# Feed-forward part of a two-block kernel on eight cores: activations as the stationary operand, 512 weight columns moving, the last 32 tokens in plain fp32

## The chip, the cores and the metric

The kernel runs on one Trainium2 chip, on all 8 of its cores, each with its own program input and no exchange between them. TensorE (PE) multiplies, with a weight load (PEld) before each product; VectorE (DVE), ScalarE (ACT) and GpSimd (POOL) work beside it; SyncE (SP) issues most DMAs. The metric is device microseconds of the slowest core. Each core computes 32 of the 256 output tokens. For these it needs a window of the 160 last tokens before its end in the first block's feed-forward part, so that part is computed eight times over in overlapping windows, and every core reads all weights.

## The reference, cut to what matters

Two transformer blocks follow each other, with d = 2048 and a sequence of 256. The part that is changed is the feed-forward part of the first:

```python
h = h + mixed @ w_out[l]
u = rms_norm(h, norm2_g[l])
gate, up = jnp.split(u @ w_gate_up[l], 2, axis=-1)     # w_gate_up: 2048 x 11264
h = h + (jax.nn.silu(gate) * up) @ w_down[l]           # w_down: 5632 x 2048
```

Before it stand the first block's attention and RWKV mixing, after it the final norm and a second block (convolution, windowed attention, expert lookup with gathered rows), whose first product is with `w_in_2`.

## The kernel before, in words

**Number format.** All products with the large weights of the first block are fp32 in effect: a value x is split in a high part (`Copy` on ACT, rounded to fp32r) and a low part (x minus high, on DVE or POOL), and hi*hi + lo*hi + hi*lo is summed in PSUM. fp32r products take one pass. A plain fp32 product needs no split and shows in the trace as two matmul instructions.

**Weights.** They come in units of 128 x 1024 (8 tiles of 128 x 128, 512 KB) in one sequence: w_qkv 48, w_z 54, w_out 32, w_gu 176, w_down 96 (16 groups of 6, of which the sixth is half full), w_in 52, w_out2 32, w_wq 32. SP fetches each into a slot of `raw` (8 slots in this part, the last four of them in `arena`); ACT `convert(g)` (line 1366) writes the high part to a slot of `wh` (6 slots, the last two named `more_w`); POOL (line 684, units with even number in this part) or DVE (line 1739, odd ones) writes the low part. SP fetches unit g+8 when unit g has been split (`wait_split`). `w_used` counts units that TensorE has used; ACT overwrites a slot of `wh` when it says so.

**Products.** `pair_unit` (lines 809, 811) holds a 128 x 128 tile of weights still and moves activations: the high part of the tile against high and low activations at once (2 x 160 = 320 columns), then its low part against the high activations (160 columns). Results lie with channels on partitions, tokens on columns. In gate/up each of 44 steps takes four units (gate two, up two); DVE adds the halves, scales by the norm, ACT takes the Silu, DVE multiplies and splits the product for the down part. In down each of 16 steps takes six units, DVE adds to the residual, ACT and DVE make squares and scaled copies for the next norm.

**Order.** Each engine's program is written out by hand and runs in order; semaphores tie them. Other places with forms of work that the change uses: the value product (line 864) has activations still and 512 weight columns moving in fp32r; `rows_unit` (line 1164), in the second block, has 64 or 32 tokens still on a group of TensorE's columns, 512 raw fp32 weight columns moving, with two or four groups side by side; line 1303 does the same with 128 columns moving; `widen` and `add_rows` (1328, 1336) alternate full-width and 32-column work; line 972 is a chain of transposes. `angles()` (lines 2060 to 2069) is a run of small DVE operations in the down part for the second block.

## Time and profile before

| | before |
|---|---|
| device time, three runs | 1563.7, 1572.1, 1629.1 us (median 1572.1) |
| the profiled execution's own time | 1563.6 us |
| its span, slowest core | 1561.7 us |
| spans of the eight cores | 1544.2 to 1561.7 us |
| PE busy | 1379.7 us, 88% |
| PEld / DVE / ACT / POOL busy | 72% / 57% / 44% / 45% |
| DMA, mean over the span | 223 GB/s |

The span runs from the first to the last instruction of one core, here the slowest. Busy time of TensorE counts overlapping products once, so its share says whether it had work, not how well that work filled it. The page also cuts the span in 40 slices of 39 us; gate, up and down lie in slices 16 to 30, and there PE shows 9 tenths or more, the granted clock 9 or more, and DMA 7.

### The profile page before, as it was taken

How to read it: one execution, taken by the hardware profiler on the slowest of the kernel's cores; microseconds unless marked ns; L12 is line 12 of the kernel's file. 1: busy time of each engine (PE TensorE's matmuls, PEld its weight loads, DVE VectorE, ACT ScalarE, POOL GpSimd, SP SyncE). 2: the span in 40 equal slices, each digit the busy share in tenths (PEclk: the TensorE clock that was granted, in tenths of full speed). 3: DMA queues.
4: the chain of work that ended last, by engine and by line, in shares of the span. 5: the costliest groups of instructions: out<-in, count | busy, mean ns of one | idle time of the engine just before them, and what ended most of it. 6: DMA issues, size and time to landing. Idle time of an engine off the chain costs nothing.

```text
span 1561.7 us, 25912 instructions; the slowest of 8 cores (1544.2 to 1561.7 us)
## 1 busy us (share of the span) xinstructions
PE 1379.7 (88%) x10712; PEld 1123.3 (72%) x10712; DVE 892.5 (57%) x1369; ACT 682.8 (44%) x1100; POOL 708.3 (45%) x397
## 2 busy tenths in 40 slices
PE   5999999988788798999999999999997787387778
PEld 4887887877777788999999999999982322122222
DVE  5541677767445787766666666677663431533334
ACT  5434665655533355555555555555541221210000
POOL 2457654421566454655555555667750000232230
PEclk9999999989999989999999999999999896689999
DMA  7667544432000467777777777767789999499997
GB/s 236 207 197 194 182 143 123 142 113 82 16 17 16 142 193 243 268 251 257 249 257 255 248 261 242 253 224 248 264 265 331 329 336 343 161 337 341 332 340 288
DMA packets 91590, 348.38 MB, mean 223 GB/s; under 512 B 10272, under 2 KB 14512, under 8 KB 83152
## 3 DMA queue, kind: packets, MB, share of 16 engines
q1 hardware_dynamic: 76368, 272.24, 52.6%
q0 software_dynamic: 11936, 72.11, 14.1%
q10 hardware_dynamic: 3168, 2.36, 0.6%
q8 instruction: 85, 1.39, 0.4%
q14 instruction: 33, 0.27, 0.1%
HBM read 345.62 MB, written 1.05 MB: 222 GB/s over the span
## 4 chain that ended last, share of the span: by engine, by line
PE 59%; DMA 20%; DVE 13%; ACT 2%; POOL 2%; issue 2%; SPq 0%; ACTq 0%; DVEq 0%; POOLq 0%
PE ps L809 29%; PE ps L811 12%; DMA arena<-v,raw 10%; PE ps L796 4%; PE ps L1060 3%; DMA under_w<-w_in 3%; DVE wl L1739 2%; PE ps L864 2%; POOL wl L684 2%; DMA under_w<-w_wq 2%; PE ps L1336 2%; DMA arena<-w_in 1%; DMA arena<-w_wq 1%; DMA xT<-x 1%; DMA raw<-w_out 1%
## 5 line engine op out<-in xcount | busy, mean ns | idle before, releaser
L809 PE MATMUL ps<-uhl,wh 128*128 128x320 f32 (+2 forms) x1488 | 414.7, 360 | 31.3 <-DVE uhl L1720 22.7
L684 POOL TENSOR_TENSOR wl<-raw,wh 128x1024 fp32r<-128x1024 f32 x123 | 303.4, 2473 | 301.7 <-ACT wh L1366 300.6
L811 PE MATMUL ps<-uhl,wl 128*128 128x160 f32 (+2 forms) x1488 | 362.8, 244 | 0.0
L809 PEld LDWEIGHTS ps<-uhl,wh 128*128 128x128 f32 x1488 | 285.7, 192 | 40.5 <-issue 21.1
L1366 ACT ACTIVATE wh<-raw 128x1024 fp32r<-128x1024 f32 x226 | 230.2, 1040 | 186.9 <-PE ps L811 96.1
L811 PEld LDWEIGHTS ps<-uhl,wl 128*128 128x128 f32 x1488 | 290.3, 195 | 0.3 <-issue 0.2
L1739 DVE TENSOR_TENSOR wl<-raw,wh 128x1024 fp32r<-128x1024 f32 (+1 forms) x103 | 179.0, 1742 | 33.4 <-ACT wh L1366 33.4
L684 POOL TENSOR_TENSOR wl<-arena,wh 128x1024 fp32r<-128x1024 f32 x45 | 113.1, 2518 | 78.3 <-ACT wh L1366 78.3
L2288 DVE SCALAR_TENSOR_TENSOR arena<-arena,ps 128x2048 f32<-128x2048 f32 x32 | 73.2, 2288 | 127.2 <-DMA arena<-v,raw 127.2
L809 PE MATMUL ps<-uhl,more_w 128*128 128x320 f32 x464 | 123.1, 349 | 0.0
L809 PE MATMUL ps<-ghl,wh 128*128 128x320 f32 x448 | 119.7, 353 | 2.4 <-DVE wl L1739 2.4
L1336 PE MATMUL ps<-arena,xT 128*32 128x512 f32 x256 | 121.4, 619 | 0.3 <-ACT xT L1684 0.3
L1729 DVE TENSOR_REDUCE ps<-ps 128x160 f32<-128x320 f32 (+1 forms) x98 | 48.9, 499 | 119.0 <-PE ps L811 118.5
L1366 ACT ACTIVATE wh<-arena 128x1024 fp32r<-128x1024 f32 x90 | 89.9, 1017 | 51.0 <-PE ps L811 51.0
L811 PE MATMUL ps<-uhl,more_w 128*128 128x160 f32 x464 | 108.8, 234 | 0.0
L811 PE MATMUL ps<-ghl,wl 128*128 128x160 f32 x448 | 106.7, 238 | 0.0
L796 PE MATMUL ps<-uhl,wh 128*128 128x256 f32 x544 | 105.8, 296 | 0.0
L1739 DVE TENSOR_TENSOR wl<-arena,wh 128x1024 fp32r<-128x1024 f32 (+1 forms) x45 | 89.5, 1992 | 8.7 <-ACT wh L1366 8.7
L796 PEld LDWEIGHTS ps<-uhl,wh 128*128 128x128 f32 x544 | 89.4, 201 | 4.5 <-issue 3.8
L1328 PE MATMUL ps<-uhl 128*128 128x512 f32 x128 | 40.0, 436 | 58.2 <-DVE arena L2288 54.4
L811 PEld LDWEIGHTS ps<-uhl,more_w 128*128 128x128 f32 x464 | 88.4, 190 | 0.0
L809 PEld LDWEIGHTS ps<-ghl,wh 128*128 128x128 f32 x448 | 85.6, 191 | 2.6 <-DVE wl L1739 2.6
(397 smaller groups left out, 2581.9 us busy)
## 6 DMA issues: line engine op xcount, KB each, us to landing
raw<-w_gu SPq DMA_DIRECT2D x88, 512.0 KB, 4.7
arena<-w_gu SPq DMA_DIRECT2D x88, 512.0 KB, 4.6
raw<-w_z SPq DMA_DIRECT2D x54, 512.0 KB, 4.5
raw<-w_qkv SPq DMA_DIRECT2D x48, 512.0 KB, 4.8
raw<-w_out SPq DMA_DIRECT2D x40, 512.0 KB, 4.5
raw<-w_down SPq DMA_DIRECT2D x40, 512.0 KB, 4.8
arena<-w_down SPq DMA_DIRECT2D x40, 512.0 KB, 4.9
under_w<-w_in SPq DMA_DIRECT2D x10, 1024.0 KB, 21.8
```

Source lines behind the costliest of these rows:

```text
L684: pool.tensor_tensor(w_lo(g)[:, 0:width], raw_of(g)[:, 0:width], w_hi(g)[:, 0:width].bitcast(F32), ALU.subtract).then_inc(lo_by["pool"], 1)
L796: ins = pe.matmul(out, w[:, at], x(c), start=first and c == n == 0, stop=last and c == UKT - 1 and n == 2)
L809: pe.matmul(bank(b)[:, at:at + 2 * n].rearrange("p (n t) -> p n t", n=2), w_hi(g)[:, tile_c], pair[:, :, k0 + c, cols], start=first and c ...
L811: ins = pe.matmul(bank(b)[:, at:at + n], w_lo(g)[:, tile_c], pair[:, 0, k0 + c, cols], start=False, stop=last and c == kt - 1, skip_group_ ...
L864: ins = pe.matmul(bank(4 + 2 * half + t).rearrange("p (n t) -> p n t", n=2), x[:, 4 * n + c, t * P:(t + 1) * P], w[:, g % RING:g % RING + ...
L1060: ins = pe.matmul(bank(at + 4 * g)[hp:hp + HD, k * CH:(k + 1) * CH], Bf[a][hp:hp + HD, k, :], rhs, start=True, stop=True)
L1328: ins = pe.matmul(bank(b), SEL[:, t, :], XN_T[:, b * 512:(b + 1) * 512], start=True, stop=True)
L1336: ins = pe.matmul(bank(4 + b)[0:OWN, :], COEF[:, t, :], VROWS[:, t % NROWS, b * 512:(b + 1) * 512], start=t == 0, stop=t == OWN - 1)
L1366: act.activation(w_hi(g)[:, 0:width], raw_of(g)[:, 0:width], ACT.Copy).then_inc(hi_ready, 1)
L1729: return dve.tensor_reduce(out, bank(b)[:, 0:2 * n].rearrange("p (n t) -> p t n", n=2), AX, ALU.add)
L1739: dve.tensor_tensor(w_lo(g)[:, 0:width], raw_of(g)[:, 0:width], w_hi(g)[:, 0:width].bitcast(F32), ALU.subtract).then_inc(lo_by["dve"], 1)
L2288: dve.scalar_tensor_tensor(out=row, in0=row, scalar=1.0, in1=ps[:, 0:4, :].rearrange("p b n -> p (b n)"), op0=ALU.mult, op1=ALU.mult, accu ...
```

## The change

Three things are changed in gate, up and down; the rest of the program is the same.

1. `four_tiles` takes the place of `pair_unit`. For a block of two units it holds the activations of 128 tokens still and moves 512 weight columns (four column tiles), three products for each of four k tiles. Then the last 32 tokens: 32 columns still, 128 raw fp32 weight columns moving, on the four column groups in turn, 16 products with no split. Results lie with tokens on partitions. Units are laid out anew by the fetch (`row_source`): 4 pieces of 1 KB for each partition instead of one of 4 KB. w_down has 88 full units instead of 96 with 16 half ones.
2. Since the plain products read `raw`, SP waits for `w_used` instead of the split before it overwrites a slot.
3. The steps around: 11 pairs of (gate, up) with 512 columns each; ACT takes the Silu with the norm as a scale per token, DVE makes the product, TensorE turns it back in five transposes (`turn_rows_back`), ACT and DVE split it. In down four blocks of 22 units; ACT copies the sums, TensorE turns them back, DVE adds four tiles at a time. The steps of the norm follow in the next block, for the last four tiles after the down part. `angles()` stands behind step 12 of the first down block.

```diff
-STAGES = [("qkv", 48), ("z", 54), ("out", 32), ("gu", 176), ("down", 96), ("in2", 52), ("out2", 32), ("wq", 32)]
+PAIRS, PAIR_U, BLOCK_U = 11, 16, 22
+STAGES = [("qkv", 48), ("z", 54), ("out", 32), ("gu", 176), ("down", 88), ("in2", 52), ("out2", 32), ("wq", 32)]
...
+            def row_source(g, name, j):
+                if name == "w_gu":
+                    n, half, s = j // PAIR_U, j // UKT % 2, j % UKT
+                    first, apart, k = 4 * UKT // 2 * n + 2 * half + 2 * s // UKT, 4, 2 * s % UKT
+                else:
+                    b, s = j // BLOCK_U, j % BLOCK_U
+                    first, apart, k = 4 * DOWN_U * b + 2 * s // UKT, DOWN_U, 2 * s % UKT
+                return A[name][first:first + 3 * apart + 1:apart, :, k * P:(k + 2) * P].rearrange("i p c -> p i c")
...
                     sp.wait_ge(w_used, g + 1 - LAST_RING)
                 elif before is not None:
-                    if before == G0 - 1 and g >= G0 + RING:
+                    if g >= G0 + RING:
                         sp.wait_ge(w_used, before + 1)
                     else:
                         wait_split(sp, before)
-                sp.dma_start(raw_of(g)[:, 0:width], A[name][j, :, 0:width]).then_inc(arrival_sem(g), 16)
+                source = row_source(g, name, j) if G0 <= g < B2 else A[name][j]
+                place = tiled(raw_of(g)) if G0 <= g < B2 else raw_of(g)
+                sp.dma_start(place, source).then_inc(arrival_sem(g), 16)
             sp.dma_start(par[:, :], A["par"]).then_inc(s_par, 16)
             for g in range(UNITS):
...
-            for n in range(FT):
-                if n >= 2:
-                    pe.wait_ge(up_sum, n - 1)
-                for j in range(2):
...
+            def four_tiles(a, r, g, hi, lo, plain, first, last, each=None):
+                for n in range(2):
+                    wait_split(pe, g + n)
                     for k in range(2):
...
+                        if each:
+                            pe.wait_ge(u_ready, each + 2 * n + k + 1)
+                        cols = slice(k * P, (k + 1) * P)
+                        for m, (x, w) in enumerate(((hi, w_hi), (lo, w_hi), (hi, w_lo))):
+                            pe.matmul(tiled(bank(a), P), x(2 * n + k), tiled(w(g + n))[:, :, cols],
+                                      start=first and n == k == m == 0, stop=last and n == k == 1 and m == 2)
+                if each == DT:
+                    pe.wait_ge(res_ready, DT)
+                if each:
+                    pe.wait_ge(last_u, (each - DT) // 4 + 1)
+                for n in range(2):
+                    for k in range(2):
+                        for q in range(4):
+                            at = q * 2 * P + k * P
+                            ins = pe.matmul(bank(r)[q * OWN:(q + 1) * OWN, 0:P], plain(2 * n + k),
+                                            raw_of(g + n)[:, at:at + P], start=first and n == k == 0,
+                                            stop=last and n == k == 1)
+                    ins.then_inc(w_used, 1)
+            def turn_rows_back(done):
+                for c in range(4):
+                    pe.transpose(bank(4)[:, c * P:(c + 1) * P], EARLY_ROWS[:, c * P:(c + 1) * P], ident)
+                pe.transpose(bank(5)[:, 0:P], LAST_ROWS, ident).then_inc(done, 1)
...
+            for n in range(PAIRS):
+                if n:
+                    pe.wait_ge(gu_kept, 2 * n)
+                for half in range(2):
+                    if n and half:
+                        pe.wait_ge(product_made, 2 * n)
+                    for s in range(4):
+                        k0 = 4 * s
+                        four_tiles(2 * half, 2 * half + 1, G0 + PAIR_U * n + UKT * half + 2 * s,
+                                   lambda k: uh[:, k0 + k, early], lambda k: ul[:, k0 + k, early],
+                                   lambda k: U_LAST[:, k0 + k, :], s == 0, s == 3,
+                                   each=DT + k0 if n == half == 0 else None)
+                        if n and s == 1 and half == 0:
+                            turn_product(n - 1)
...
+            pe.wait_ge(gu_kept, 2 * PAIRS)
+            pe.wait_ge(product_made, 2 * PAIRS)
+            for b in range(4):
+                if b >= 2:
+                    pe.wait_ge(rows_kept, 2 * b - 2)
+                for s in range(PAIRS):
+                    if b == 0:
+                        pe.wait_ge(gu_ev, s + 1)
+                        pe.wait_ge(gh_ready, 2 * s + 2)
+                    k0 = 4 * s
+                    four_tiles(b % 2, 2 + b % 2, D0 + BLOCK_U * b + 2 * s, lambda k: gh[:, k0 + k, :],
+                               lambda k: gl[:, k0 + k, :], lambda k: G_LAST[:, k0 + k, :], s == 0, s == PAIRS - 1)
+                    if s == 1 and b == 0:
+                        turn_product(PAIRS - 1)
+                    elif s == 1:
+                        turn_down(b - 1)
...
+            for n in range(PAIRS):
+                for u in range(PAIR_U):
+                    g = G0 + PAIR_U * n + u
+                    convert(g + W2)
+                    if n == 0 and u == 5:
+                        root(2, rstd[:, 0:N1], nrm[:, 0:N1])
+                    if n and u == 3:
+                        high_parts(n - 1)
+                    if u == 7:
+                        act.wait_ge(w_used, g + 1)
+                        if n:
+                            act.wait_ge(product_made, 2 * n)
+                        else:
+                            act.wait_ge(token_rstd, 1)
+                        act.activation(GS, bank(0), ACT.Silu, scale=TOKEN_RSTD[:, 0:1]).then_inc(gu_kept, 1)
...
+                else:
+                    act.wait_ge(rows_turned, b)
+                act.activation(EARLY_ROWS, bank(b % 2), ACT.Copy).then_inc(rows_kept, 1)
+                act.activation(LAST_ROWS, bank(2 + b % 2)[:, 0:P], ACT.Copy).then_inc(rows_kept, 1)
+            for d in range(DT - 4, DT):
+                norm_down(d)
...
+            def make_product(n):
+                dve.wait_ge(w_used, G0 + PAIR_U * (n + 1))
+                dve.wait_ge(gu_kept, 2 * n + 2)
+                if n:
+                    dve.wait_ge(gu_turned, n)
+                dve.scalar_tensor_tensor(out=EARLY_ROWS, in0=bank(2), scalar=TOKEN_RSTD[:, 0:1], in1=GS,
+                                         op0=ALU.mult, op1=ALU.mult).then_inc(product_made, 1)
+                dve.scalar_tensor_tensor(out=LAST_ROWS, in0=bank(3)[:, 0:P], scalar=TOKEN_RSTD[:, 1:2], in1=GS_LAST,
...
+            for b in range(4):
+                for u in range(BLOCK_U):
+                    if b == u == 0:
+                        finish_pair(PAIRS - 1, 0)
+                    g = D0 + BLOCK_U * b + u + W2
+                    if g < B2 and low_maker(g) == "dve":
+                        split(g)
+                    if b == 0 and u:
+                        finish_pair(PAIRS - 1, u)
+                    if b == 0 and u == 12:
+                        angles()
+                    if b and u == 4:
+                        add_down(b - 1)
+                    if b and u in (6, 8, 10, 12):
+                        squares_down(4 * (b - 1) + (u - 6) // 2)
+            add_down(3)
```

**TensorE, at a unit's and a block's boundary in gate/up** (`uhl` are the activations' parts, `wh`/`wl`/`more_w` the weights' parts, `raw`/`arena` the unsplit weights). Before, the end of an up tile and the next gate tile:

```order
L811 MATMUL ps<-uhl,wl 128x160
L809 MATMUL ps<-uhl,wh 128x320
L811 MATMUL ps<-uhl,wl 128x160
L809 MATMUL ps<-uhl,wh 128x320 [waits w_lo_pool,up_sum]
L811 MATMUL ps<-uhl,wl 128x160
```

The same place in the change, the second block of a pair, with the turn of the pair before behind it:

```order
L1148 MATMUL ps<-wl,uhl 128x512
L1148 MATMUL ps<-wh,uhl 128x512 x2
L1148 MATMUL ps<-wl,uhl 128x512
L1158 MATMUL ps<-raw,arena 32x128 x16
L1167 MATMUL ps<-consts,arena 128x128 [waits product_made]
L1167 MATMUL ps<-consts,arena 128x128 x3
L1168 MATMUL ps<-consts,arena 128x128
L1148 MATMUL ps<-wh,uhl 128x512 [waits w_lo_pool]
```

Every twelve products of 512 columns are now followed by sixteen small ones, and in 14 places of this part by a turn as well: 132 changes from full-width to grouped work and as many back.

**SP, at the start of gate/up.** Before, the fetches of units 0 to 7 and on:

```order
L657 DMA raw<-w_gu 128x1024 [waits w_lo_dve]
L657 DMA arena<-w_gu 128x1024 [waits w_used] x4
L657 DMA raw<-w_gu 128x1024 [waits w_lo_pool]
L657 DMA raw<-w_gu 128x1024 [waits w_lo_dve]
L657 DMA raw<-w_gu 128x1024 [waits w_lo_pool]
```

In the change:

```order
L672 DMA raw<-w_gu 128x4x256 [waits w_lo_pool]
L672 DMA raw<-w_gu 128x4x256 [waits w_lo_dve]
L672 DMA arena<-w_gu 128x4x256 [waits w_used] x4
L672 DMA raw<-w_gu 128x4x256 [waits w_used] x4
L672 DMA arena<-w_gu 128x4x256 [waits w_used] x4
```

From unit 8 on, and up to the first units of w_in, each fetch waits for TensorE's use of the slot's last unit.

## Rows read from the trace of the kernel before

**Rows 1.** The page, chain that ended last, shares by engine.
```profile
PE 59%; DMA 20%; DVE 13%; ACT 2%; POOL 2%; issue 2%; SPq 0%; ACTq 0%; DVEq 0%; POOLq 0%
```

**Rows 2.** Table by stretch: length, busy us (instructions) of each engine, clock, DMA share, GB/s.
```profile
603.00:1162.00 559.00, 552.06 (x4223) 551.66 (x4221) 370.34 (x480) 318.38 (x426) 344.83 (x135) 0.99 0.75 253
700.00:800.00 100.00, 100.00 (x771) 100.00 (x771) 64.34 (x97) 57.36 (x73) 57.77 (x24) 1.00 0.77 254
1160.00:1230.00 70.00, 53.91 (x256) 18.54 (x254) 28.18 (x38) 11.96 (x24) 1.14 (x2) 0.93 0.99 330
...
15.00:20.00 5.00, 1.86 (x8) 1.59 (x7) 2.17 (x4) 1.83 (x3) 0.00 (x0) 1.00 0.96 274
521.00:525.00 4.00, 4.00 (x32) 3.92 (x31) 1.58 (x5) 2.54 (x3) 3.71 (x4) 1.00 0.97 289
```

**Rows 3.** Timeline at the start of gate/up: start, length, instruction, [idle before <-releaser].
```profile
603.01 0.41 PE L809 MATMUL ps<-uhl,wh 128*128 128x320 f32 x1
...
609.88 0.63 PE L809 MATMUL ps<-uhl,wh 128*128 128x320 f32 x1 [4.57 <-DVE uhl L1720]
...
610.39 1.23 DVE L1739 TENSOR_TENSOR wl<-raw,wh 128x1024 fp32r<-128x1024 f32 x1 [0.56 <-ACT wh L1366]
610.45 0.55 PE L809 MATMUL ps<-uhl,wh 128*128 128x320 f32 x1
...
610.93 0.55 PE L809 MATMUL ps<-uhl,wh 128*128 128x320 f32 x1
```

**Rows 4.** TensorE's waits between 603 and 1162 us: total, times, longest.
```profile
PE ps L809 <- DVE wl L1739: 2.4, 1, 2.4
```

**Rows 5.** Timeline of TensorE in the value product.
```profile
140.17 0.61 PE L864 MATMUL ps<-wh,uhl 128*128 128x512 f32 x2
140.62 0.39 PE L864 MATMUL ps<-wl,uhl 128*128 128x512 f32 x1
140.85 0.61 PE L864 MATMUL ps<-wh,uhl 128*128 128x512 f32 x2
```

**Rows 6.** Timeline of TensorE where it changes between grouped and full-width work.
```profile
1173.53 1.94 PE L1164 MATMUL ps<-under_w,under_u 128*64 128x512 f32 x8
1175.30 1.89 PE L1164 MATMUL ps<-arena,under_u 128*64 128x512 f32 x8
...
1208.73 1.07 PE L1164 MATMUL ps<-arena,under_u 128*32 128x512 f32 x8 [1.38 <-DMA arena<-w_in]
1209.72 1.10 PE L1182 MATMUL ps<-arena 128*128 128x64 f32 x8
...
1397.48 1.19 PE L1328 MATMUL ps<-uhl 128*128 128x512 f32 x4
1398.60 1.90 PE L1336 MATMUL ps<-arena,xT 128*32 128x512 f32 x4
```

**Rows 7.** Timeline of TensorE at line 1303, four groups, 128 columns moving.
```profile
1327.41 0.73 PE L1303 MATMUL ps<-arena 128*32 128x128 f32 x16
1327.97 1.04 PE L1164 MATMUL ps<-arena 128*32 128x512 f32 x8
```

**Rows 8.** Timeline of TensorE, a chain of eight transposes.
```profile
417.37 1.09 PE L972 MATMUL ps<-consts,arena 128*128 128x128 f32 x8
```

**Rows 9.** Timeline of DVE at the angles: their first step, and the split behind them.
```profile
1012.85 0.23 DVE L2060 CAST misc<-misc 128x160 f32<-128x160 int32 x1
...
1022.42 0.69 DVE L1739 TENSOR_TENSOR wl<-arena,wh 128x512 fp32r<-128x512 f32 x1
```

**Rows 10.** Groups by line, 603 to 1162 us: busy us, mean ns, idle before, releaser.
```profile
L684 POOL TENSOR_TENSOR wl<-arena,wh 128x1024 fp32r<-128x1024 f32 x45 | 113.1, 2518 | 78.3 <-ACT wh L1366 78.3
...
L1739 DVE TENSOR_TENSOR wl<-raw,wh 128x1024 fp32r<-128x1024 f32 (+1 forms) x45 | 90.5, 2019 | 9.1 <-ACT wh L1366 9.1
L1366 ACT ACTIVATE wh<-arena 128x1024 fp32r<-128x1024 f32 x90 | 89.9, 1017 | 51.0 <-PE ps L811 51.0
```

**Rows 11.** DMAs of w_gu, from issue to landing.
```profile
DMA to landing us min/median/max: 3.4/4.7/9.2
```

**Rows 12.** Timeline of TensorE in the w_in stage, its longest wait for weights.
```profile
1183.67 3.12 PE L1164 MATMUL ps<-under_w,under_u 128*64 128x512 f32 x8 [4.21 <-DMA under_w<-w_in]
```

More of the change, by code:

```diff
@@ new lines, in _ @@
+            early = slice(W0, W0 + P)
+            for n in range(PAIRS):
[12 more added lines that the diff above has]
+                            turn_product(n - 1)
+                    if n == half == 0:
@@ L1197, in _ @@
                     rows_unit(b, B2 + UKT * b + k, U2, 2 * k, late_conv, 2 * k)
+                    if b == 0 and k == 1:
+                        turn_down(3)
                     if b == 0 and k == SQUARES_AFTER:
@@ L1365, in convert @@
                     act.wait_ge(w_used, before_w(g))
-                act.activation(w_hi(g)[:, 0:width], raw_of(g)[:, 0:width], ACT.Copy).then_inc(hi_ready, 1)
+                act.activation(w_hi(g), raw_of(g), ACT.Copy).then_inc(hi_ready, 1)
             def ahead(g, n=2):
@@ L1611, in _ @@
                 act.activation(U2[:, d, :], xT[:, d, LATE], ACT.Identity, scale=prm("n1b", d)).then_inc(uh_ready, 1)
-                for g in range(D0 + DOWN_U * (d + 1) + 4, min(D0 + DOWN_U * (d + 2), B2)):
-                    convert(g)
+            for b in range(4):
+                for u in range(BLOCK_U):
+                    g = D0 + BLOCK_U * b + u
+                    if g + W2 < B2:
+                        convert(g + W2)
+                    if b == 0 and u == 3:
+                        high_parts(PAIRS - 1)
+                    if b and u in (5, 7, 9, 11):
+                        norm_down(4 * (b - 1) + (u - 5) // 2)
+                act.wait_ge(w_used, g + 1)
+                if b == 0:
+                    act.wait_ge(gu_turned, PAIRS)
+                else:
[4 more added lines that the diff above has]
+                norm_down(d)
             def keep_rows(n, b, done, scale=1.0):
                 if n >= 2:
-                    act.wait_ge(rows_turned, n - 1)
+                    act.wait_ge(rows_turned, DOWN_TURNED + n - 1)
                 act.wait_ge(w_used, done)
@@ new lines, in low_parts, with finish_pair @@
+            def low_parts(n):
+                dve.wait_ge(gh_ready, 2 * n + 1)
+                tiles = slice(4 * n, 4 * n + 4)
+                dve.tensor_tensor(gl[:, tiles, :], bank(4).rearrange("p (c t) -> p c t", c=4),
+                                  gh[:, tiles, :].bitcast(F32), ALU.subtract).then_inc(gu_ev, 1)
+            def finish_pair(n, u):
+                if u == 0:
+                    make_product(n)
+                if u == 3:
+                    low_parts(n)
+            for n in range(PAIRS):
+                for u in range(PAIR_U):
+                    if n and u == 0:
+                        finish_pair(n - 1, u)
+                    g = G0 + PAIR_U * n + u + W2
+                    if low_maker(g) == "dve":
+                        split(g)
+                    if n == 0 and u == 5:
+                        rstd_by_token()
+                    if n and u:
+                        finish_pair(n - 1, u)
@@ L2069, in angles, with add_down @@
                 dve.tensor_scalar(posf, r0, -1.0, math.pi / 2, ALU.mult, ALU.add).then_inc(sin_in, 1)
[L2071 to L2085 removed]
+            def add_down(b):
+                dve.wait_ge(rows_turned, b + 1)
+                x = xT[:, 4 * b:4 * b + 4, LATE]
+                by_tile = lambda m, width: m[:, 0:4 * width].rearrange("p (c t) -> p c t", c=4)
+                dve.tensor_tensor(x[:, :, 0:P], x[:, :, 0:P], by_tile(bank(4), P), ALU.add)
+                dve.tensor_tensor(x[:, :, P:N1], x[:, :, P:N1], by_tile(bank(5), OWN), ALU.add)\
+                    .then_inc(res_ready, 4)
@@ new lines, in squares_down @@
+            def squares_down(d):
+                add_square(6, 2 * DT + 2 * d + 1, SQ2[:, d % 2, 0, :], ACC2[:, 0, :], d == 0, d == DT - 1)
+                add_square(7, 2 * DT + 2 * d + 2, SQ2[:, d % 2, 1, :], ACC2[:, 1, :], d == 0, d == DT - 1)
+            for b in range(4):
+                for u in range(BLOCK_U):
+                    if b == u == 0:
+                        finish_pair(PAIRS - 1, 0)
+                    g = D0 + BLOCK_U * b + u + W2
+                    if g < B2 and low_maker(g) == "dve":
+                        split(g)
+                    if b == 0 and u:
[6 more added lines that the diff above has]
+                        squares_down(4 * (b - 1) + (u - 6) // 2)
@@ L2088, in _ @@
+            add_down(3)
+            for d in range(DT - 4, DT):
+                squares_down(d)
             nrmN, nrm1N = nrm[:, 0:N1], nrm1[:, 0:N1]
```

159 lines of the change are left out of this document (68 added, 91 removed).

## Prediction

> **What bounds the kernel now.** I read the chain that ended last first: TensorE holds 59% of it, DMA 20% [rows 1]. Then the table by stretch [rows 2]: over the 559 us of gate, up and down TensorE is busy 552.1 at clock 0.99, the DMA engines 0.75 at 253 GB/s, no other engine over two thirds. Behind it, in the stage of w_in, the DMA share is 0.99 and TensorE waits. So in the stretch that is changed TensorE's own pace is the time, and in the next one DMA's. The stretch starts at 603.0; TensorE stands still once for 4.57 us [rows 3] and once for 2.4 [rows 4].
>
> **The old product.** 771 matmuls in 100 us [rows 2] are 259.4 ns per pair. I count in blocks: two units of weights, 16 tiles of 128 by 128, 4.150 us. There are 132 (176 units of w_gu, 80 full and 16 half ones of w_down): 547.8 us. The other 11.2 us are the two waits and the pairs behind them, which take 0.48 us instead of 0.26 (610.45 to 610.93), the lower of the two clock levels [rows 3].
>
> **The new block**, for the same 16 tiles:
> - 12 rounded products of 512 columns. The value product has this very form: three take 0.68 us [rows 5], 12 take 2.72.
> - 16 plain products of 128 columns on 32-column groups. Each fp32 product is recorded as two instructions, so 32. On two groups, 8 of 512 columns take 1.77 us [rows 6]: a round over the groups is 0.4425 us, 0.111 for 128 columns. On four groups 32 are 8 rounds: 0.885 us.
> - Changes of form. Full-width work between grouped work: four products of 512 columns take 1.12 us (1397.48 to 1398.60) where 4 x 0.2267 = 0.907 would do, so 0.213. Grouped work between full-width work: 0.99 us (1208.73 to 1209.72) for two rounds, 0.885, so 0.105 [rows 6]. Each block pays both: 0.32 us.
>
> Together 3.925 us, 132 of them 518.1: 29.7 us less than before. Without the changes of form it would be 72 less: most of what long moving operands save is given back there. The Trainium skill, page TensorEngine Tiling (Array Packing), section Key Properties, says that changing the tiling mode drains TensorE, which speaks against this order of work; the trace agrees with these 0.32 us. Its section on available configurations has four independent tiles of 128 by 32; by that alone, with no drain, a block would be 3.61 us.
>
> The bounds of the block. Dearest: where exactly the plain form runs (128x32 by 128x128), 16 instructions take 0.56 us [rows 7], 35 ns each, 1.12 for 32: a block of 4.16. That place starts out of other grouped work and partly at the lower clock, so I take the 0.885. Cheapest: no cost for changes of form, 3.61.
>
> **What is added on TensorE.** Eleven products and three of the four down blocks are turned back in this stretch, five transposes each. Eight of that form take 1.09 us [rows 8], five 0.6: 8.4 us. The fourth down turn falls into the w_in stage, which waits for DMA anyway. Before the down part TensorE waits once for the last product: DVE takes 2.0 us for 1024 columns [rows 10], so 1.0 for 512 and 0.3 for the 32-token part: 1.3 us.
>
> **The start.** Before, TensorE stood until 609.88. Now the first block can run, and the second needs unit 3, whose DVE split runs 610.39 to 611.62 [rows 3], a little later for four added small operations. So 9 us pass with one block done: 5.1 lost, and 1.7 more at the lower clock: 6.8 us.
>
> **The angles** keep DVE from 1012.85 to 1022.42 [rows 9], and a wait of 2.4 us and slow pairs came of it. After, they stand behind the 13th step of the first down block. ACT can convert unit 19 only after seven blocks (27.5 us), DVE is then still in the angles, and the split comes at about 37 where TensorE arrives at 35.3: 2 us, and 1.7 at the lower clock: 3.7.
>
> Sum: 518.1 + 8.4 + 1.3 + 6.8 + 3.7 = 538.3 against 559.0: 20.7 us less.
>
> **What must stay hidden.** Per block ACT converts two units (2 x 1.02), POOL splits one in 2.5, DVE one in 2.0 [rows 10], against 3.9 us. ACT's norms in three down blocks add four small operations per block of work, some 1.5 us: 3.6 of 3.9, tight, for 12 blocks. If they slipped by 0.3 us each it would be 4 us.
>
> **The weights' way in** changes twice. First, pieces of 1 KB instead of 4 KB. In rows 2 the 640 B pieces of x (521 to 525 us) reach 289 GB/s at a share of 0.97, 4 KB ones 330 at 0.99. Per piece and engine that is 34 and 197 ns, on a line between them 52 ns for 1 KB, 312 GB/s. The lower bound is 1 KB rows of x mixed with weights, 274 at 0.96 (15 to 20 us): 285 GB/s. Needed are 1.05 MB per 3.99 us, 263 GB/s. It fits under both with little over, and I add nothing. The Trainium skill, page DMA: Bandwidth & Descriptors, section Specifications, puts the line rate at 512 B and more; by that the pieces cost nothing at all, and the sum stays. The 640 B row lies under the 4 KB row here, and I go by the row.
>
> Second, a slot is free only when TensorE has used it, both units of a block at its end, instead of after the split. From there on: first landing 4.7 us [rows 11], the second 1.7 behind at 312 GB/s, 6.4; conversion 1.0, split 2.0: 9.4 us; for POOL's unit 4.7 + 1.0 + 2.5 = 8.2. TensorE comes to these units three blocks later, at 11.8: room of 2.4 us. So the wait that replaces the one on splits is covered by the blocks in the ring; behind it in SP's queue are only later weights. At the hand-over the first w_in fetches wait for use as well, so about one unit less is under way when the DMA-bound stage begins: 2 us. The norms of the last four tiles end some 7 us later than before behind the down part; the wait for weights that is there anyway (4.21 us at 1183.67 [rows 12]) and the ring ahead of it hide that, so nothing, at worst 3.
>
> **Forecast.** -20.7 + 2 = -18.7 us on the profiled execution's 1563.6: **1545 us**, 1.2% less. Of the three runs shown the fastest is 1563.7 and the median 1572; I forecast against the former.
>
> **Rivals.**
> 1. The ring runs dry (slower). Place: SP's wait on use. If the way from use to split exceeds three blocks, each us over costs a third per block, 44 us in all. With second landings of 10.5 us instead of 6.4 the way is 13.5, 1.7 over, +75: 1620 us. It decides past 2% from landings of 10.0 on. For it: DMA will be near 0.85 busy, and 9.2 was the longest landing already. Against: the median of 4.7. 10%.
> 2. Dearer pieces, on either engine: 35 ns on TensorE, a block of 4.16, +31: 1576; or 1 KB pieces at 250 GB/s, 4.19 us, +35: 1580. For it: both margins are thin. Against: rows 2 and 6. 20%.
> 3. Changes of form cost half of it: block 3.77, -21: 1524; nothing: 1503. For it: two places only, and a wait may hide in them. Against: both directions show it. 18%.
> 4. It doesn't do what it says, the groups run one after the other: 32 x 0.111 = 3.55 us, a block of 6.6, +353: 1898. Rows 7 exclude nearly all of it. 1%.
>
> The forecast's own case, 1530 to 1558: 51%.
>
> **The numbers.** 2% is about what a measurement of this kernel can tell from no change, 31 us: under 1532 is faster, over 1595 slower. Faster: rival 3 and a little of the forecast's edge, 20%. Slower: rivals 1 and 4, 11%. Within: 69%. The range leaves out 1 and 4 and the far end of 3, and reaches over 2: 1518 to 1585.
>
> **What would show it.** The stretch of gate, up and down near 538 us; rounded products 227 ns apart; 32 small instructions in 0.9 us; 0.32 us of changes of form per block; DMA share 0.8 to 0.9; w_gu landing in under 8 us; few waits for splits. TensorE waiting for splits that wait for conversions that wait for w_gu would be rival 1. A share of 0.97 and more, or small products 35 ns apart, rival 2.

## The result, and the profile after

The changed kernel takes 1600.95 us in the median of four runs (1595.5 to 1606.7); the kernel before, beside it, 1563.7 to 1572. Some executions of either kernel show the cores of one half of the chip at a lower clock and take longer; they are left out of every time and ratio here. The ratio is 1.021, 95% interval 1.016 to 1.027. That is slower, though whether by more than 2% is open; the forecast was 1545 us, 1.2% less. Most of it lies in the stretch that was changed. It takes 569 to 586 us, by core, where it took 553 to 560 before. What follows takes 404 us in the median of the cores, as before (405). On the slowest core it takes 409 against 399, so there 27 of the 37 us by which the span grew are in the stretch.

The page of the changed kernel (the slowest core, 6), its head and its chain:

```profile
span 1598.5 us, 28888 instructions; the slowest of 8 cores (1566.5 to 1598.5 us)
...
DMA packets 191823, 348.56 MB, mean 218 GB/s; under 512 B 10144, under 2 KB 149552, under 8 KB 183376
...
PE 47%; DMA 29%; DVE 14%; issue 4%; ACT 3%; POOL 2%; SPq 0%; ACTq 0%; DVEq 0%; POOLq 0%
```

TensorE held 59% of the chain before and DMA 20% [rows 1]; now 47 and 29. The table by stretch: us, TensorE busy, weight loads, DVE, ACT and POOL busy, granted clock, DMA share, GB/s.

```profile
603.16:1189.42 586.26, 548.37 (x5879) 410.38 (x5880) 311.68 (x220) 310.48 (x365) 327.80 (x131) 0.97 0.88 238
700.00:800.00 100.00, 91.61 (x989) 68.56 (x988) 50.83 (x30) 51.88 (x56) 57.13 (x23) 0.99 0.92 243
```

In [rows 2] TensorE was busy 100 of 100 us there, at a DMA share of 0.77 and 254 GB/s. Now the DMA engines are busier and move less. A weight unit of gate and up lands later (before: 3.4/4.7/9.2 us [rows 11]):

```profile
DMA to landing us min/median/max: 4.9/8.7/13.1
```

What TensorE waited for in the stretch (total us, times, longest):

```profile
PE ps L1167 <- DVE arena L2169: 21.0, 10, 3.3
PE ps L1148 <- issue: 7.4, 1, 7.4
PE ps L1148 <- POOL wl L698: 4.3, 3, 2.5
PE ps L1148 <- POOL more_w L698: 4.0, 3, 1.9
```

The largest is not a wait for weights. Line 1167 turns the product back, line 2169 makes it on DVE. The chain of waits shows what made DVE late (start, us, what); this piece is whole, and its pattern comes back once per pair:

```profile
780.91 1.05 PE ps L1158 x32
781.97 0.02 issue
781.99 12.05 DMA arena<-w_gu
794.04 0.02 issue
794.06 1.07 ACT wh L1444
795.13 0.02 issue
795.15 0.06 DVE wl L1849
795.22 1.08 issue
796.29 0.75 DVE arena L2167
797.04 0.27 DVE arena L2169
797.31 0.04 issue
797.36 0.65 PE ps L1167 x4
```

TensorE frees a slot at 781.97, SP fetches into it, the unit lands 12 us later, ACT converts it, DVE splits it (1.23 us from 795.15 on, most of which this view calls issue), and only then, in the order of its program, makes the product for which TensorE stands. A wait costs more than its length: from 798.50 to 802.30, behind this one of 3.2 us, the granted clock was 0.55 in the mean, so mostly the lower of its two levels (1.2 and 2.4 GHz), and the block there took 5.52 us instead of 4.00. The 55 longest pieces of the chain between 640 and 960 us hold nine such transfers, of 8.8 to 13.1 us.

### The profile page after: what moved, and what is told of

The parts are those of the page before. It is cut to its first block, busy times and chain, and to the rows that moved or that the text cites. A ratio compares the mean times of both kernels' runs of the same rounds, so it can differ in the third digit from the quotient of the medians.

```text
span 1598.5 us, 28888 instructions; the slowest of 8 cores (1566.5 to 1598.5 us)
## 1 busy us (share of the span) xinstructions
PE 1380.1 (86%) x12371; PEld 981.0 (61%) x12371; DVE 841.0 (53%) x1118; ACT 680.7 (43%) x1056; POOL 693.6 (43%) x393
## 4 chain that ended last, share of the span: by engine, by line
PE 47%; DMA 29%; DVE 14%; issue 4%; ACT 3%; POOL 2%; SPq 0%; ACTq 0%; DVEq 0%; POOLq 0%
PE ps L1148 17%; DMA arena<-v,raw 10%; DMA arena<-w_gu 7%; PE ps L1158 6%; PE ps L809 4%; PE ps L822 4%; PE ps L1073 3%; DMA under_w<-w_in 3%; DVE wl L1849 2%; PE ps L877 2%; PE ps L824 2%; DMA raw<-w_out 2%; DMA arena<-w_in 1%; PE ps L1415 1%; DMA arena<-w_wq 1%
## 5 line engine op out<-in xcount | busy, mean ns | idle before, releaser
L1849 DVE TENSOR_TENSOR wl<-raw,wh 128x1024 fp32r<-128x1024 f32 x101 | 183.2, 1815 | 104.3 <-ACT wh L1444 104.3
L822 PE MATMUL ps<-uhl,wh 128*128 128x320 f32 (+2 forms) x544 | 165.2, 377 | 24.2 <-DVE uhl L1831 15.9
L1148 PE MATMUL ps<-wh,uhl 128*128 128x512 f32 x472 | 160.6, 422 | 7.4 <-POOL wl L698 4.3
L1849 DVE TENSOR_TENSOR wl<-arena,wh 128x1024 fp32r<-128x1024 f32 x44 | 91.9, 2088 | 99.6 <-ACT wh L1444 99.5
L824 PE MATMUL ps<-uhl,wl 128*128 128x160 f32 (+2 forms) x544 | 138.5, 255 | 0.0
L822 PEld LDWEIGHTS ps<-uhl,wh 128*128 128x128 f32 x544 | 107.3, 197 | 33.5 <-issue 20.6
L1148 PEld LDWEIGHTS ps<-wh,uhl 128*128 128x128 f32 x472 | 88.3, 198 | 35.2 <-issue 8.9
L824 PEld LDWEIGHTS ps<-uhl,wl 128*128 128x128 f32 x544 | 108.9, 200 | 0.3 <-issue 0.2
L1148 PE MATMUL ps<-wl,uhl 128*128 128x512 f32 x236 | 96.5, 409 | 0.0
L809 PEld LDWEIGHTS ps<-uhl,wh 128*128 128x128 f32 x544 | 90.9, 205 | 4.5 <-issue 3.8
L1148 PE MATMUL ps<-more_w,uhl 128*128 128x512 f32 x348 | 89.0, 404 | 4.4 <-POOL more_w L698 4.0
```

The lines of the kernel that those rows point to most:

```text
L809: ins = pe.matmul(out, w[:, at], x(c), start=first and c == n == 0, stop=last and c == UKT - 1 and n == 2)
L822: pe.matmul(bank(b)[:, at:at + 2 * n].rearrange("p (n t) -> p n t", n=2), w_hi(g)[:, tile_c], pair[:, :, k0 + c, cols], start=first and c ...
L824: ins = pe.matmul(bank(b)[:, at:at + n], w_lo(g)[:, tile_c], pair[:, 0, k0 + c, cols], start=False, stop=last and c == kt - 1, skip_group_ ...
L1148: pe.matmul(tiled(bank(a), P), x(2 * n + k), tiled(w(g + n))[:, :, cols], start=first and n == k == m == 0, stop=last and n == k == 1 and ...
L1849: dve.tensor_tensor(w_lo(g), raw_of(g), w_hi(g).bitcast(F32), ALU.subtract).then_inc(lo_by["dve"], 1)
```

## Experiments

The eight slots of `raw`, used in turn, are called the ring. Theories: **A**, the four short pieces of a unit, 2 MB apart, make the weights land late. **B**, the later release of the slots costs by itself. **C**, DVE's order (split first, then product) lets late weights through to TensorE. **D**, the changes of form are dearer than forecast.

### Whole rows again (A)

```diff
-                source = row_source(g, name, j) if G0 <= g < B2 else A[name][j]
-                place = tiled(raw_of(g)) if G0 <= g < B2 else raw_of(g)
-                sp.dma_start(place, source).then_inc(arrival_sem(g), 16)
+                sp.dma_start(raw_of(g), A[name][j]).then_inc(arrival_sem(g), 16)
...
-    out["w_gu"] = units(gu)
+    out["w_gu"] = in_fetch_order(units(gu), False)   # host: out[j] = the pieces that row_source(j) names
```

(w_down in the same way; `row_source` is gone.)

> The host lays w_gu and w_down out in the order in which they are fetched, so that each unit is one transfer of whole 4 KB rows instead of 1 KB pieces; the bytes, their order and every wait are those of the changed kernel. Theory A (the short pieces lengthen the landings, and the ring has no time left for it): gate and up units land in about 5 us in the median instead of 8.7, ScalarE's waits for w_gu (179 us in the changed kernel) fall below 40 us, the feed-forward takes about 540 us and the whole 1555 to 1565 us. Theory B (raw slots that come free only with the product are too few at any length of piece): landings shorten, but the waits of the conversions for w_gu stay above 100 us and the time within 10 us of the changed kernel's 1600. Theory C (TensorE waits because VectorE makes the product behind a split): the ten waits at the turned product, 21 us, stay; 1590 us or more.

Measured: 1560.3 us, 40.7 less than the changed kernel; ratio to the kernel before 0.994 (0.990 to 0.998). The stretch takes 543 to 546 us, by core. ACT still waits 136 us for w_gu, so that part of the expectation was wrong: this is idle time of an engine that TensorE did not wait for. TensorE's waits at the product are gone, which theory C did not expect. Landing, and the table by stretch:

```profile
DMA to landing us min/median/max: 3.8/5.5/10.3
```

and

```profile
700.00:800.00 100.00, 100.00 (x1093) 75.08 (x1095) 57.41 (x35) 57.44 (x62) 59.41 (x25) 1.00 0.81 260
```

### The same short pieces at other spacings (A)

```diff
-                    first, apart, k = 4 * UKT // 2 * n + 2 * half + 2 * s // UKT, 4, 2 * s % UKT
+                    first, apart, k = 4 * 6 * n + 2 * half + 2 * s // UKT, 6, 2 * s % UKT
```

That is 3 MB; the host leaves two unused units behind each four. For 4 MB the numbers are 8 and four. In the third run the source is `A[name][j].rearrange("i p c -> p i c")` from a host array of [unit, 4, 128, 256].

> The pieces stay 1 KB, but the four pieces of a gate or up unit are 3 MB apart in memory instead of 2 MB (two unused units behind each four), as those of w_down are. If the spacing of 2 MB is what makes w_gu land later (8.7 us) than w_down (5.6 us), gate and up units now land in about 5.6 us in the median and the time falls to 1560 to 1575 us. If the length of the pieces alone counts, or what else the memory carries during gate and up, landings stay at 8 to 9 us and the time at 1595 to 1605.

> As the run with 3 MB, but the four pieces of a gate or up unit lie 4 MB apart. If spacings that are a power of two are what makes the memory slow, landings are again 8.5 us or more and the time 1595 or more. If 2 MB was bad only because nearby column tiles are read together, and farther is better, landings are 6.5 us or less and the time 1570 or less.

> The changed kernel with w_gu and w_down laid out by the host so that a unit is one contiguous 512 KB, but still fetched in pieces of 1 KB: the four pieces of a row are 128 KB apart, and the pieces of neighbouring rows follow each other in memory. Spacing of 3 MB instead of 2 MB brought the landing of a gate or up unit from 8.6 to 6.5 us, whole rows brought it to 5.4. If the length of a piece sets what is left (6.5 against 5.4), landings are about 6.5 us and the time 1565 to 1570, as at 3 MB. If it is all a matter of where the pieces lie, landings are 5.4 us and the time 1560.

Measured: 3 MB 1563.0 us, ratio 0.997 (0.994 to 1.001); 4 MB 1617.4, a single run and so no ratio; close together 1563.5, ratio 0.997 (0.994 to 0.999). Landings and the stretch from 700 to 800 us, at 3 MB, one view behind the other:

```profile
DMA to landing us min/median/max: 4.4/6.6/9.4
```

and

```profile
700.00:800.00 100.00, 99.74 (x1099) 74.97 (x1088) 52.39 (x34) 56.37 (x61) 60.76 (x25) 1.00 0.94 258
```

at 4 MB:

```profile
DMA to landing us min/median/max: 5.4/9.4/17.0
```

and

```profile
700.00:800.00 100.00, 90.32 (x933) 67.53 (x933) 42.21 (x28) 45.11 (x51) 49.61 (x20) 0.93 0.79 205
```

and close together:

```profile
DMA to landing us min/median/max: 4.7/6.1/11.0
```

and

```profile
700.00:800.00 100.00, 100.00 (x1110) 75.25 (x1110) 56.82 (x34) 56.07 (x61) 61.22 (x25) 1.00 0.86 262
```

GB/s over share is what the 16 engines would move if always busy: before 330 (254 over 0.77), whole rows 321, short pieces close together 305, 3 MB apart 274, 2 MB 264, 4 MB 259. So 1 KB pieces as such cost 5% of the rate and no time that shows; where they lie costs the rest. At 3 MB (274) no time shows, at 2 and 4 MB it does. That powers of two are the rule is suggested by three points, not shown, and 128 KB is one as well, though there neighbouring rows adjoin.

### Product before split (C)

```diff
-                    if n and u == 0:
-                        finish_pair(n - 1, u)
                     g = G0 + PAIR_U * n + u + W2
+                    if u == PAIR_U - 1:
+                        finish_pair(n, 0)
                     if low_maker(g) == "dve":
                         split(g)
...
-                if b == u == 0:
-                    finish_pair(PAIRS - 1, 0)
```

> VectorE makes the product of a pair of halves before it splits the sixth unit of the next pair instead of behind it; nothing else is moved. Theory C: TensorE's waits at the turned product (21 us, ten times) fall to under 3 us, and the time by 15 to 20 us, to about 1583. Theory A: TensorE then waits for splits instead at the same places, since the weights are late anyway; the waits at the product vanish, the time falls by under 6 us.

Measured: 1575.7 us, 25 less; ratio to the kernel before 1.003 (1.000 to 1.006). Landings stay at 9 us (the page's median is 8.8 and 9.5 for the two kinds of slot). The ten waits at the turn are gone, and what is left is (the 6.0 is the hand-over to the down part):

```profile
PE ps L1148 <- POOL wl L698: 8.7, 7, 3.0
PE ps L1148 <- DVE arena L2169: 6.0, 1, 6.0
...
PE ps L1148 <- DVE wl L1849: 2.2, 3, 1.1
PE ps L1148 <- POOL more_w L698: 1.7, 2, 1.0
```

Theory A by itself, that late weights would be waited for at the same places anyway, was wrong. They pass mostly unseen once nothing that TensorE needs sooner is queued behind them. Late weights and this order together made most of the loss; taking away either one is enough for 25 or more of the 41 us.

### Fewer changes of form (D), and edits together

```diff
+                if (g - G0) // 2 % 2 and not each:
+                    for n in range(2):
+                        wait_split(pe, g + n)
+                        plain_products(r, g, plain, n, first, last)
+                    for n in range(2):
+                        rounded(a, g, hi, lo, n, first, last).then_inc(w_used, 1)
+                    return
...
```

The rounded and the plain products stand in functions of their own for this, `rounded` and `plain_products`.

> In every second block of two units TensorE does the plain products first and the rounded ones behind them, so that the last form of a block is the first of the next and TensorE changes its form 132 times instead of 264. If a change of form costs what the raw spacing shows (about 0.1 us into the plain products, 0.2 us out of them), the calm block shrinks from 4.00 to about 3.85 us on average, 20 us over 132 blocks. Theory A: since the stretch of gate and up is held by the landings and not by TensorE, the gate and up part gives nothing back and the down part its 7 us; time about 1590. If TensorE sets the time: about 1580. If a change of form costs nothing and the gap belongs to the first small product whatever comes before, the time stays at 1600.

Measured: 1593.4 us, ratio 1.015 (1.011 to 1.019): some 8 us less, about what theory A gave it, but the intervals overlap, so it is not told apart from the changed kernel. The next two have this edit on top of whole rows, the first of them with the product first as well (no new lines).

> Whole 4 KB rows, the product ahead of the split, and plain products first in every second block, together. With landings of 5.3 us TensorE sets the time of both parts, so that the alternation now earns all of its 0.17 us a block (3.83 instead of 4.00 in the raw spacing of the run before): 22 us less over 132 blocks than the 545 us of the run with whole rows alone, 523 us. Theory A and the price of the changes of form: 1538 us, if the stage behind it (w_in, which its transfers hold at 330 GB/s) starts as much earlier as the feed-forward ends; that stage already took 6 us longer behind the shorter feed-forward of whole rows, so 5 to 10 us may be given back: 1538 to 1550. Rival: the time does not follow TensorE at all any more, since weights stream at their limit: 1558 or more.

> Whole 4 KB rows and plain products first in every second block, with VectorE's product left behind the split. If the wait at the turned product was only the place where late weights came through, it stays away, and the time equals that of the run with all three edits, 1540. If the order of VectorE's work costs on its own, part of the 21 us of waits at the turned product comes back: 1550 or more.

Measured: 1539.8 us, ratio 0.982 (0.978 to 0.986), with all three; 1544.7, 0.986 (0.981 to 0.992), without the product first: not told apart. With whole rows DVE's order costs no time that these runs can tell, though TensorE's wait at the hand-over is 6.8 us with the split first and 3.2 with the product first. TensorE's timeline, in the run with whole rows alone:

```profile
780.73 3.06 PE L1135 MATMUL ps<-more_w,uhl 128*128 128x512 f32 x12
783.72 1.08 PE L1145 MATMUL ps<-raw,arena 128*32 128x128 f32 x32
784.73 0.72 PE L1135 MATMUL ps<-wh,uhl 128*128 128x512 f32 x2
```

and in the run with all three:

```profile
778.76 1.95 PE L1139 MATMUL ps<-raw,arena 128*32 128x128 f32 x64
...
781.46 0.62 PE L1131 MATMUL ps<-wh,uhl 128*128 128x512 f32 x2
781.92 0.39 PE L1131 MATMUL ps<-wl,uhl 128*128 128x512 f32 x1
782.15 0.62 PE L1131 MATMUL ps<-wh,uhl 128*128 128x512 f32 x2
...
786.43 1.95 PE L1139 MATMUL ps<-arena 128*32 128x128 f32 x64
```

A block is 4.00 us (780.73 to 784.73). Two blocks in turn are 7.67 (778.76 to 786.43): one way there and back saved is 0.33, as forecast, so theory D falls. Three rounded products are 0.69 us apart (781.46 to 782.15).

### The transfers' limit, without the plain products (A)

```diff
-                for n in range(2):
-                    for k in range(2):
-                        for q in range(4):
+                if last:
+                    for q in range(4):
...
```

A slot now comes free at its last rounded product.

> The changed kernel with the plain fp32 products of the last 32 tokens left out, but for four small ones at the end of each group of tiles that give the banks a value; those tokens' feed-forward is not computed. Slots come free at the last rounded product. A block is then 12 rounded products, about 2.9 us, for which 360 GB/s would be needed, so the transfers set the stretch and show their rate. Theory A: gate and up (92 MB) stream at the 265 GB/s that the changed kernel's full slices show, 348 us, and down (46 MB) at 290, 159 us; the feed-forward takes 500 to 510 us, though TensorE has work for 385. If the ring and its release set the time and not the rate, the stretch follows TensorE to about 430 us.

> The same, with w_gu and w_down as whole 4 KB rows. Theory A: they stream at up to 330 GB/s; the stretch takes 420 to 445 us, at least 60 us less than with short pieces. If the length of the pieces makes no difference to a stream at its limit: the same as the run with short pieces.

Measured, one run each: 1564.1 and 1481.6 us. From 700 to 800 us with short pieces,

```profile
700.00:800.00 100.00, 79.77 (x343) 58.54 (x343) 54.94 (x33) 53.67 (x59) 63.22 (x24) 0.91 0.92 245
```

and with whole rows:

```profile
700.00:800.00 100.00, 91.27 (x424) 69.95 (x424) 82.10 (x42) 66.16 (x74) 91.20 (x29) 0.97 0.87 302
```

With a quarter of TensorE's work gone the short pieces still move 245 GB/s, as in the changed kernel (243), and the slowest core's stretch is 560 us instead of 586. So it is not TensorE's work that holds them there; that the ring gives no more at these landings (10 us) is the likely reason, argued and not shown. Both stretches are longer than I expected (560 instead of 500 to 510, and 474 instead of 420 to 445): in gate and up the first stayed at a share of 0.86 to 0.92 (1.00 was reached only in the down part), and in the second POOL's splits are probably the next limit, 91 of 100 us. The 82 us between the two come from the pieces and where they lie, the only edit between them.

### The kernel before, with one half of the change at a time (B)

```diff
...
+                if name == "w_gu":
+                    n, s = j // 16, j % 8
+                    first, k = 16 * n + 2 * (j // 8 % 2) + s // 4, 2 * (s % 4)
+                    place = place.rearrange("p (i c) -> p i c", c=2 * P)
+                    source = A[name][first:first + 13:4, :, k * P:(k + 2) * P].rearrange("i p c -> p i c")
...
-                    if before == G0 - 1 and g >= G0 + RING:
+                    if g >= G0 + RING:
```

The first part alone is the run with short pieces (of w_gu only; the host permutes the array to match), the second alone that with the later release.

> The kernel before, with only the transfers of w_gu cut into four pieces of 1 KB, 2 MB apart, as the change has them (the host permutes the array so that the same weights arrive). Its slots still come free with the split, and its block takes 4.15 us, for which 253 GB/s are needed. If the pieces' rate alone makes the loss (theory A without B), its w_gu landings grow from 4.7 to 8 us or more and the kernel slows by 10 to 30 us, to 1580 to 1600. If the loss needs both, pieces and slots that come free later (A with B), landings grow to 7 to 9 us but the earlier release covers it: the time stays within 5 us of 1570.

Measured: 1570.8 and 1571.5 us, too few for a ratio. So the same kernel was run again, more often.

> The kernel before with short pieces alone, again, for an interval: its two usable runs were 5 us over those of the kernel before. With the early release covering the long landings: ratio 1.002 to 1.006. If the pieces' rate alone made the loss of the changed kernel: 1.01 or more.

> The kernel before with its whole rows, but SP waits in gate, up and down for the use of a slot instead of its split, as the change has it. If the later release costs only where landings are long (A with B), the way from use to split, 4.7 + 1.0 + 2.5 us, is still covered by the units in the ring: within 5 us of the kernel before. If it costs on its own (B): slower by 10 us or more.

> The kernel before with both, short pieces 2 MB apart and release at use. A with B: the loss of the changed kernel appears here, 20 to 40 us over the kernel before, with the splits waited for by TensorE. If the release has no share: the same as with short pieces alone, some 5 us. If landings grow shorter because fewer transfers are under way at a time, the loss lies between.

Ratios: short pieces 1.008 (1.006 to 1.011), later release 1.003 (1.001 to 1.006), both 1.009 (1.006 to 1.012). In us on 1563.5, beside which they ran: 13, 5 and 14. Landing with short pieces alone:

```profile
DMA to landing us min/median/max: 4.9/11.7/16.5
```

Landing and TensorE's first waits with both:

```profile
DMA to landing us min/median/max: 5.5/9.7/14.9
```

and

```profile
PE ps L815 <- POOL wl L690: 8.8, 4, 5.2
PE ps L815 <- DVE wl L1745: 7.3, 5, 2.5
```

Theory B falls as the cause of the loss: by itself the release costs 5 us (1 to 9), and on top of short pieces 1, which is not told from none. So does "A with B" as these expectations put it: short pieces alone already cost the old kernel 13. In the changed kernel, where the chain above starts at the release, no run parts the two; its plain products read `raw`, so it has no earlier release to try. With both halves the old kernel loses 14 us and not 33. What is missing in it is the product queued behind a split, and its block is longer (4.15 us), so it asks for less; that these make the difference is argued, not tried.

### The two gaps that were left

The run with the three edits has two waits of its own, at the hand-over to the down part and behind the angles:

```profile
PE ps L1139 <- DVE wl L1850: 5.4, 2, 5.0
PE ps L1131 <- issue: 3.2, 1, 3.2
```

```diff
-            pe.wait_ge(product_made, 2 * PAIRS)
...
-                    four_tiles(b % 2, 2 + b % 2, D0 + BLOCK_U * b + 2 * s, ...
+                    four_tiles(2 * (b % 2), 2 * (b % 2) + 1, D0 + BLOCK_U * b + 2 * s, ...
...
-                    if b == 0 and u == 12:
-                        angles()
+                    if b == 0 and u > 8:
+                        next(angle_steps, None)
```

> The run with whole rows, product first and alternating order, and two more edits against the two gaps of TensorE that it showed: the first four column tiles of down use the two banks of gate instead of one of gate and one of up, so that they need not wait for the last product (3.6 us), and the eleven steps of the angles are spread over eleven splits instead of standing in a row ahead of one (5.2 us). TensorE's time falls by 8 to 9 us; if the stage behind follows, 1531, and if the transfers of w_in hold the end there, 1536 to 1540.

Measured: 1533.8 us, ratio 0.978 (0.975 to 0.981), 2.2% less than the kernel before and the best here. The stretch shrank from 522 to 530 us, by core, to 516 to 519, so TensorE gave its 9 us, and about 6 arrived at the end. What follows the stretch takes 411 us in the median of the cores in this run, 409 with the three edits and 412 with whole rows alone, against 405 before. DMA is 0.92 busy there. What in it gives these 4 to 7 us back was not tried.

## Why the prediction was wrong

The forecast was 1545 us, a range of 1518 to 1585, and 11% for slower; it came to 1601. Step by step:

- **What bounds the kernel.** That TensorE's own pace would stay the time was wrong for the changed kernel, and right once the weights come in time. With whole rows the stretch takes 546 us on the slowest core where the sum said 538.3.
- **The block**, 3.925 us forecast: 4.00. The changes of form were right (0.32 forecast, 0.33 by the alternating order). The rounded products were mis-sized: three take 0.69 to 0.70 us and not the 0.68 of [rows 5], so 12 take 2.79 and not 2.72. That is nearly all of the 0.075 us by which a block is longer, 10 us over 132 blocks. 32 small instructions took 1.01 us with the change to the next block, so the 35 ns apiece of rival 2 did not come.
- **The weights' way in, "I add nothing".** This is the step that failed. The 312 GB/s for 1 KB pieces came from rows in which the pieces follow one another in memory (15 to 20 and 521 to 525 us [rows 2]); for such pieces it holds, 305 were measured close together. The change's pieces lie 2 MB apart, and those move 264. That is no more than the 263 that the text itself put as the need, so landings grew to 8.7 us. The lower bound of 285 was none: none of its rows has pieces that lie MB apart. The rule of 512 B, drawn on there from the Trainium skill's page DMA: Bandwidth & Descriptors, section Specifications, would have the pieces cost nothing. The runs agree for pieces close together, within 5%, and not for those 2 to 4 MB apart (259 to 274 against 321 for whole rows).
- **The room of 2.4 us.** It was worked out for TensorE's next products with the weights, three blocks behind the release. The turn of the product is closer. It stands two blocks (8.0 us) behind the end of a pair; the slot of the unit that DVE must split ahead of the product is freed one block (4.0) before that end. From release to product: landing, conversion 1.07, split 1.1, product 1.0. In the chain above that is 15.3 us (781.97 to 797.31), 12.05 of them the landing, against 12.0 to spare: 3.3 over, as long as TensorE's longest wait. By the same sum a landing of over 8.7 us makes TensorE wait, and 8.7 is the median. The product queued on DVE behind the split was the wait that I had not costed. Rival 1 had the direction and the transfers right and the place wrong: it put the point of decision at landings of 10 us, and had 10%.
- **The last product, 1.3 us.** The wait was 7.4 in the changed kernel, 6.0 with whole rows alone, and 2.2 more went to the lower clock in the block behind it. It too stood behind a split; with the product first and whole rows the wait was 3.2.
- **The start, 6.8 us.** With whole rows the first seven blocks took 2.8 us more than 4.00 each.
- **The turns, 0.6 us each.** By the eight in [rows 8] five are 0.68, not 0.6; in the run with whole rows a block with a turn takes 4.52 us, 0.52 more. The 8.4 us came to about 7.
- **The angles, 3.7 us.** In the changed kernel and with whole rows TensorE never waited over 0.5 us for a split of DVE. Only with the alternating order was there a wait behind them, 5.0 us in the run with three edits.
- **The hand-over to w_in, +2 us.** What follows the stretch takes as long in the changed kernel as it did; with whole rows, where the stretch ends early, 412 us in the median of the cores, 7 more. So the term was too small there.

Taken together: 1545 forecast, 1560 with the pieces repaired. Of these 15 us 8 are in the stretch: 10 for the block and 7 for the last product were too little, 4 for the start, 4 for the angles and 1 for the turns too much. Errors of opposite sign cancel there, which was luck. Some 5 more are the stage behind. The 41 us from 1560 to 1601 are late weights, and 25 of them were let through by DVE's order.

## What to carry to other kernels

Price a transfer by rows whose addresses look like its own. Its piece size alone said 312 GB/s, its spacing made it 264; the host can lay the data out for nothing. When a transfer gets slower, look not for who reads its data next but for who is queued behind the wait for it: here a 1 us operation behind a split let through 25 us. And where two forms of work alternate, turning the order round in every second block halves the changes (0.33 us for each one there and back, some 16 us of 1560 here).

## What the hardware showed unexpectedly

**Spacing of pieces.** The same bytes in the same 1 KB pieces took a median of 6.1 us (128 KB apart, rows adjoining), 6.6 (3 MB), 8.7 (2 MB) and 9.4 us (4 MB) to land in the changed kernel. Landing depends on more than the spacing: the kernel before, with the same pieces 2 MB apart, showed 11.7 us with the early release and 9.7 with the later one. GB/s over share hardly does: 259 (246 over 0.95), 262 (238 over 0.91) and 264. Why the spacing counts, and whether it would with fewer than eight cores reading, no run here shows.

**DVE held by GpSimd.** In the run with three edits, DVE's steps of the angles:

```profile
980.21 2.44 DVE L2208 CAST misc<-misc 128x160 f32<-128x160 int32 x1
982.69 0.30 DVE L2209 TENSOR_SCALAR misc<-misc 128x160 f32<-128x160 f32 x1
983.03 0.24 DVE L2210 TENSOR_SCALAR misc<-misc 128x160 f32<-128x160 f32 x1
...
986.74 2.40 DVE L2214 TENSOR_SCALAR misc<-misc 128x160 f32<-128x160 f32 x1
989.17 0.24 DVE L2215 TENSOR_SCALAR misc<-misc 128x160 f32<-128x160 f32 x1
```

and GpSimd's splits beside them:

```profile
979.61 2.95 POOL L685 TENSOR_TENSOR wl<-raw,wh 128x1024 fp32r<-128x1024 f32 x1 [0.40 <-ACT wh L1445]
983.40 2.39 POOL L685 TENSOR_TENSOR more_w<-arena,more_w 128x1024 fp32r<-128x1024 f32 x1 [0.85 <-ACT more_w L1445]
986.68 2.36 POOL L685 TENSOR_TENSOR wl<-arena,wh 128x1024 fp32r<-128x1024 f32 x1 [0.88 <-ACT wh L1445]
```

A step of 0.24 us takes 2.40 when it starts 0.06 us behind a split (986.74 behind 986.68) and ends with it (989.14, 989.04). Eleven short steps in a row are 10 us for this reason, and one at a time between DVE's own splits they hid. The Trainium skill, page SBUF — State Buffer, section SBUF: two separate sides, says that the two engines share a pair of ports, and that of a GpSimd operation and a DVE operation of certain kinds (in a two-port mode, or with two inputs in SBUF) the first to start holds the pair for its whole instruction; these rows agree.
